# A two-layer diffusion backbone on one core: plain fp32 context products and modulation, and the first experts' low parts on VectorE

### What does this kernel compute?

```python
for i in range(DEPTH):                                    # 2 layers
    m  = (silu(c)     @ w_mod[i] + b_mod[i]).reshape(b, 6, D_MODEL)   # w_mod[i]: 1024 x 6144
    mc = (silu(c_ctx) @ w_mod[i] + b_mod[i]).reshape(6, D_MODEL)
    xn = _rmsnorm(h,  norm1_g[i]) * (1 + m[:, 1, None]) + m[:, 0, None]
    cn = _rmsnorm(hc, norm1_g[i]) * (1 + mc[1]) + mc[0]
    # layer 0: y, yc = scan and neighbourhood attention, from xn @ w_in and cn @ w_in
    # layer 1: y = grouped-query attention
    h = h + m[:, 2, None] * y
    # second norm, then experts:
    # _moe: a sigmoid router picks 2 of 32 experts for each token;
    #       hid = silu(x @ w_gate[e]) * (x @ w_up[e]);  out = hid @ w_down[e]
```

### Which lines change?

Four things change.

1. The modulation is plain fp32 from unsplit weights. A piece is now one block of 128 rows by 2048 columns. Four matmuls of 512 columns go to PSUM partitions 0, 32, 64 and 96, thus to four column groups of the array. The ring is nine raw buffers. The bias comes in eight DMAs of 12 KB, the values are stored in groups of 2048 columns, and the residual stream, the row statistics and the gains of the first norm are loaded and made inside this stage. The first `norm_stage` starts with them (`prepared=True`).
2. In the `xbc` product the context jobs are one plain fp32 matmul per 128-row block instead of three split ones, from the raw weights and from `xT`. A raw buffer is therefore refilled only when TensorE is done with its piece.
3. GpSimd's five subtractions in the router stage are gone. VectorE does them at the start of the expert stage.
4. The five loads that followed them in the router stage now stand at the head of SyncE's list in the expert stage.

```diff
@@ modulation_stage
-    product = Product(k, "mod", groups, rings(k, "mod", k.work_at, 4, k.work_at + 8192, 3, 2048), evacuate, load_bias, store)
+    CH, J, I = 512, 4, 2 * MOD // 2048
+    slots = [k.rw[:, 8 * D + a * 2048:8 * D + (a + 1) * 2048] for a in range(6)]
+    slots += [k.xt_r[:, a * 2048:(a + 1) * 2048] for a in range(3)]
+    rows = [k.r23[32 * j:32 * j + 2, 0:I * CH] for j in range(J)]
+    pieces = [(i, kk) for i in range(I) for kk in range(KD)]
...
+            for c in range(4, len(pieces)):
+                if c >= R:
+                    sp.wait_ge(used, J * (c - R + 1))
+                load(c)
+                if c == KD + R:
+                    store(0)
+                    sp.dma_start(k.h[:, 0:LT, :], io["x"][0].rearrange("(t p) d -> p t d", p=P)).then_inc(stream_in, 16)
...
+            for c, (i, kk) in enumerate(pieces):
+                pe.wait_ge(w_in[c % R], 16 * (c // R + 1))
+                if i >= 2 and kk == 0:
+                    pe.wait_ge(taken, J * (i - 1))
+                for j in range(J):
+                    pe.matmul(k.ps[32 * j:32 * j + 2, i % 2 * J + j, :], c_cols[:, kk:16:8],
+                              slots[c % R][:, j * CH:(j + 1) * CH], start=(kk == 0), stop=(kk == KD - 1)).then_inc(used, 1)
@@ product_stage
                 if c >= R:
                     sp.wait_ge(lo_ok, c - R + 1)
+                    if p.plain:
+                        whole_use(sp, c - R)
...
+                        if len(stat) == 1:
+                            mm = pe.matmul(bank(j), stat[0], move[0], start=start, stop=stop)
+                        else:
+                            mm = split_products(pe, bank(j), stat, move, start, stop)
@@ router_stage
-            for i in range(RAW, RAW + SPLIT):
-                sp.wait_ge(lo_g, i - RAW + 1)
-                load_piece(k, layer, r, sp, i, seq[i])
...
-            for i in range(SPLIT):
-                pool.wait_ge(hi_ok, i + 1)
-                pool.tensor_tensor(r["low"][i], r["raw"][i], r["high"][i].bitcast(F32), ALU.subtract).then_inc(lo_g, 1)
@@ experts_stage
-            for i in range(RAW + SPLIT, len(seq)):
+            for i in range(RAW, len(seq)):
                 wait_low(sp, i - RAW)
                 load_piece(k, layer, r, sp, i, seq[i])
...
+            low("wg", 0, 0)
+            low("wg", 0, 1)
+            low("wu", 0, 0)
             low_rows_T(0)
+            low("wu", 0, 1)
+            low("wg", 1, 0)
             low_rows_T(1)
```

More of the change, by code:

```diff
@@ L222, in _ @@
             act.activation(c_cols, k.ps[:, 7, 0:16], ACT.Silu).then_inc(silu_ok, 1)
-            act.wait_ge(silu_ok, 1)
-            act.activation(c_hi, c_cols, ACT.Copy).then_inc(hi_ok, 1)
+            act.wait_ge(stream_in, 32)
+            link = Chain(act, squared)
+            for t in range(NT):
+                link(act.activation(junk, k.h[:, t, :], ACT.Square, accum_out=stat[:, 0, t:t + 1]))
+            act.activation(stat[:, 1, :], stat[:, 0, :], ACT.Sqrt, bias=k.eps, scale=1.0 / D).then_inc(root, 1)
         @block.vector
         def _(dve):
-            dve.wait_ge(hi_ok, 1)
-            dve.tensor_tensor(c_lo, c_cols, c_hi.bitcast(F32), ALU.subtract)
-    product.run(load_stream)
+            dve.wait_ge(bias_in, 16 * 2 * J)
+            for i in range(I):
+                dve.wait_ge(used, J * KD * (i + 1))
+                for j in range(J):
+                    part = rows[j][:, i * CH:(i + 1) * CH]
+                    dve.tensor_tensor(part, k.ps[32 * j:32 * j + 2, i % 2 * J + j, :], part, ALU.add).then_inc(taken, 1)
+                if i == I - 2:
+                    dve.wait_ge(root, 1)
+                    dve.reciprocal(stat[:, 2, :], stat[:, 1, :])
+                    dve.wait_ge(gains_in, 16 * 5)
+                    for cond in range(2):
+                        dve.scalar_tensor_tensor(out=gains[:, cond, :], in0=gains[:, cond, :], scalar=1.0, in1=g,
+                                                 op0=ALU.add, op1=ALU.mult).then_inc(gain_ready, 1)
 class NormRows:
@@ L250, in norm_stage @@
 def norm_stage(k, src, tiles, g_row, mod, xT, scratch, rows_out=None, out=None, prefetch=None,
-               split=None, interleaved=False, rows=None, between=(), logits=None):
+               split=None, interleaved=False, rows=None, between=(), logits=None, prepared=False):
     nc = k.nc
@@ L288, in _ @@
         def _(sp):
-            if not rows:
+            if not rows and not prepared:
                 sp.dma_start(g, g_row.to_broadcast([P, D])).then_inc(g_in, 16)
-            if mod and not rows:
+            if mod and not rows and not prepared:
                 for cond in range(2):
@@ L314, in stats @@
                 act.activation(stat[:, 1, i:i + 1], stat[:, 0, i:i + 1], ACT.Sqrt, bias=k.eps, scale=1.0 / D).then_inc(root, 1)
-            for i in range(3 if turning else T):
+            for i in range(0 if prepared else 3 if turning else T):
                 stats(i)
@@ L319, in _ @@
                 for i, t in enumerate(tiles):
-                    if i + 3 < T:
+                    if i + 3 < T and not prepared:
                         stats(i + 3)
@@ L425, in __init__ @@
         self.loaded = 0
+        self.plain = False
     def slot(self, slots, c):
@@ L468, in free_slot, with whole_use @@
         if c >= S:
-            _, _, last, js = runs[c - S]
-            if last:
-                eng.wait_ge(prod, js[-1] + 1)
-            else:
-                eng.wait_ge(used, sum(1 for run in runs[:c - S + 1] if not run[2]))
+            whole_use(eng, c - S)
+    def whole_use(eng, c):
+        _, _, last, js = runs[c]
+        if last:
+            eng.wait_ge(prod, js[-1] + 1)
+        else:
+            eng.wait_ge(used, sum(1 for run in runs[:c + 1] if not run[2]))
     def split_and_take(which, eng, split):
@@ L581, in pieces_of, with channel_major_group @@
             for a in range(0, w.shape[0] // P, depth)]
-def channel_major_group(x, pieces, n_tiles, groups, dsts, dst_of):
+def channel_major_group(x, pieces, n_tiles, groups, dsts, dst_of, plain=None):
     jobs = []
@@ L589, in operands @@
             def operands(kk, w, ct=ct, a=a, b=b):
-                return [part_[:, ct * P:(ct + 1) * P] for part_ in w], [x_[:, kk, a:b] for x_ in x]
+                c = slice(ct * P, (ct + 1) * P)
+                if plain is not None and a == N_LAT:
+                    return [w[2][:, c]], [plain[:, kk, a:b]]
+                return [part_[:, c] for part_ in w[:2]], [x_[:, kk, a:b] for x_ in x]
             jobs.append(([P, b - a], operands, "vs"[len(jobs) % 2]))
```

141 lines of the change are left out of this document (79 added, 62 removed).

### What does the profiler show before the change?

One profiled execution on the slowest core, in us unless ns is written; L12 is line 12 of the kernel. 1 busy time (PEld: TensorE's weight loads), 2 busy tenths in 40 slices (PEclk: granted clock), 3 DMA queues, 4 the chain that ended last, 5 costly groups with the idle time before them and its releaser, 6 DMA issues. The chain is left out here.

```text
span 3141.8 us, 31642 instructions
## 1 busy us (share of the span) xinstructions
PE 2601.5 (83%) x12180; PEld 1989.4 (63%) x12180; DVE 1989.0 (63%) x2162; ACT 1552.8 (49%) x1757; POOL 804.5 (26%) x342
## 2 busy tenths in 40 slices
PE   6959878759997778569999998284997499999993
PEld 2338666547885446558888886273445388888882
DVE  6841587533224773768988775627664688887773
ACT  5631252221113552347777775323552177777772
POOL 0000055010001110235665553000000355655531
PEclk9969766879999889679999999596999599999996
DMA  8930021111224112449999994401001589999992
GB/s 306 368 113 22 23 91 51 54 54 67 88 54 77 16 11 94 178 164 382 370 368 381 372 372 187 181 28 40 1 1 64 188 323 356 367 379 370 359 351 99
DMA packets 167063, 578.74 MB, mean 184 GB/s; under 512 B 45044, under 2 KB 59996, under 8 KB 117756
## 3 DMA queue, kind: packets, MB, share of 16 engines
q1 hardware_dynamic: 147839, 555.65, 48.7%
q0 software_dynamic: 19072, 21.05, 2.0%
HBM read 579.13 MB, written 43.63 MB: 198 GB/s over the span
## 5 line engine op out<-in xcount | busy, mean ns | idle before, releaser
L1963 ACT ACTIVATE expert_parts<-expert_raw 128x2048 fp32r<-128x2048 f32 x374 | 714.3, 1921 | 150.3 <-PE ps L1797 150.0
L1856 DVE TENSOR_TENSOR expert_parts<-expert_raw,expert_parts 128x2048 fp32r<-128x2048 f32 x310 | 752.1, 2466 | 46.5 <-ACT expert_parts L1963 46.5
L1797 PE MATMUL ps<-expert_parts,expert_rows_T 128*128 128x512 f32 x3072 | 746.4, 398 | 4.7 <-DVE expert_rows_T L2015 4.7
L1797 PEld LDWEIGHTS ps<-expert_parts,expert_rows_T 128*128 128x128 f32 x3072 | 574.6, 189 | 140.4 <-DVE expert_rows_T L2015 5.5
L1797 PE MATMUL ps<-expert_parts,expert_hidden_T 128*128 128x512 f32 x1536 | 365.9, 394 | 7.5 <-issue 7.5
L1797 PEld LDWEIGHTS ps<-expert_parts,expert_hidden_T 128*128 128x128 f32 x1536 | 292.1, 190 | 70.9 <-issue 7.9
L1856 POOL TENSOR_TENSOR expert_parts<-expert_raw,expert_parts 128x2048 fp32r<-128x2048 f32 x64 | 304.8, 4762 | 22.4 <-ACT expert_parts L1963 20.6
L1819 POOL DMA_INDIRECT pairs<-expert_rows,misc x64 | 112.1, 1752 | 503.5 <-ACT expert_rows L1983 503.5
L1813 POOL DMA_INDIRECT expert_rows<-rows,misc x64 | 175.5, 2743 | 78.4 <-DVE misc L1698 36.7
L399 PE MATMUL ps<-const,work 128*128 128x128 f32 x224 | 53.5, 419 | 137.7 <-DVE work L373 92.5
L1797 PE MATMUL ps<-mod_parts,cond_parts 128*2 128x512 f32 x576 | 137.6, 402 | 17.9 <-DVE mod_parts L544 17.9
(11 more groups left out here) (342 smaller groups left out, 4581.5 us busy)
## 6 DMA issues: line engine op xcount, KB each, us to landing
expert_raw<-in_moe_w_gate_dram SPq DMA_DIRECT2D x128, 1024.0 KB, 6.9
expert_raw<-in_moe_w_up_dram SPq DMA_DIRECT2D x128, 1024.0 KB, 7.4
expert_raw<-in_moe_w_down_dram SPq DMA_DIRECT2D x128, 1024.0 KB, 8.1
mod_raw<-in_w_mod_dram SPq DMA_DIRECT2D x48, 1024.0 KB, 6.5
naqkv_raw<-in_ab_w_in_dram SPq DMA_DIRECT2D x24, 512.0 KB, 3.7
work<-pairs SPq DMA_DIRECT2D x20, 512.0 KB, 9.2
work<-cums SPq DMA_DIRECT2D x24, 384.0 KB, 4.4
work<-mods SPq DMA_DIRECT2D x12, 512.0 KB, 8.3
```

The costliest lines, as they stand in the source:

```text
L1797: mm = pe.matmul(out, stat[a], move[b], start=(first and i == 0), stop=(last and i == 2))
L1856: return eng.tensor_tensor(r["low"][i % SPLIT], r["raw"][i % RAW], r["high"][i % SPLIT].bitcast(F32), ALU.subtract)
L1963: act.activation(r["high"][i % SPLIT], r["raw"][i % RAW], ACT.Copy).then_inc(hi_ok, 1)
```

### What were the times without the change?

| | |
|---|---|
| median of 3 runs | 3143.61 us (3143.24 to 3146.08) |
| the profiled execution | 3143.55 us |
| its span from the first to the last instruction | 3141.8 us |
| PE busy | 2601.5 us (83%) |
| VectorE busy | 1989.0 us (63%) |
| ScalarE busy | 1552.8 us (49%) |
| GpSimd busy | 804.5 us (26%) |
| mean granted TensorE clock | 0.883 |

### What happened to the run time?

The changed kernel takes 3095.32 us, the median of 4 runs (3093.18 to 3097.77), against 3144.56 us for the kernel before (4 runs, 3143.24 to 3146.08). The forecast was 3090 us, range 3078 to 3107. The profiled execution took 3094.36 us, with a span of 3092.6 us, so 49.2 us less than the one of before.

A forecast was written before the change was run, and what follows sets the result against it. It took TensorE and DMA as both near their limit in modulation, VectorE as bound in routers, TensorE in projection and experts. Terms -24.1 - 1.0 + 6.7 - 42.5 + 7.2 = -53.7 us gave 3090 us, range 3078 to 3107.

The forecast's parts named there:

- Modulation, weights: Modulation: plain matmuls make the DMA the bound, 56.1 MB in 139.2 us, last piece at 149.6.
- The price of a piece: Modulation: a piece's eight TensorE records, two at a time, cost 1.72 us, under the DMA's 2.6.
- The rate: Modulation: weights stream at 403 GB/s, bounded by 365 and 420 GB/s.
- the small transfers: Modulation: small bias transfers add 2 us to the weight stream.
- The DMA rival: Modulation: longer rows gain nothing, the stream stays at 365 GB/s, 14.5 us more, 3104 us; chance 0.15.
- Modulation, end: Last modulation piece to the norm's first scaling: scaling at 158.1 instead of 182.18, -24.1 us.
- The reciprocals: First norm's later tiles: five reciprocals of 0.20 us each go, -1.0 us.
- Scan projection: Context jobs: a plain matmul is 0.07 us dearer than three split ones, 96 times, +6.7 us.
- The change of kind: Projection: switching between split and plain matmuls is unpriced; at another 0.3 us for each of 48, bound +20 us.
- Routers: Router stages: without GpSimd's subtractions VectorE's slow operations shorten, -21.1 us in layer 0, -21.4 in layer 1, together -42.5.
- Experts: Expert stages: three VectorE subtractions delay TensorE's first product, +3.6 us in each layer, +7.2.
- The loads: Expert stages: five moved loads fill a DMA hole; the rival that they are missed costs 28 us, 3118 us, chance 0.05.

The follow-up runs named there:

- e10: Changed kernel with a modulation piece's four matmuls in two places of the array instead of four; 3093.55 us, one run.
- e12: Changed kernel with modulation weights written in 2 KB rows and the ring cut to four slots; 3108.32 us, one run.
- e6: Changed kernel with padded modulation slots, so DMA writes rows of 2 KB instead of 8 KB, eight slots; 3100.51 us, one run.
- e3: Changed kernel with the scan projection's context jobs as three split matmuls again; 3088.19 us, ratio 0.9809.
- e4: Kernel before with only the five weight loads moved to the expert stage, GpSimd keeping its subtractions; 3149.41 us, one run.
- e8: Changed kernel with the router's bias loaded in the norm stage ahead of the router stage; 3095.13 us, one run.
- e1: Kernel before with the router and expert part of the change alone; 3113.97 us, ratio 0.9895.
- e7: Changed kernel with the first two low parts on VectorE at the end of the router stage; 3088.63 us, ratio 0.9814.

### Why was the prediction right, and where it was not?

**Modulation, weights: right bound, price and rate off.** That the DMA takes TensorE's place is right: TensorE waits for weights 0.56 us and more ahead of each piece. The price of a piece was taken as 1.72 us with two matmuls at a time. It is 1.04 us at the higher clock and 1.89 at the lower; e10's pairs, 0.43 us apart, have the 1.72 us that were taken. As said there, every price under 2.6 gives the same time, and e10 shows it. The rate was the mis-sized term: 403 GB/s taken, 416 to 422 measured, at their mean of 419 then 56.1 / 0.419 = 133.9 us for 139.2. The first scaling came 5.6 us earlier than forecast (152.54 for 158.1), and that is -5.3 for the rate, -1.0 for the stage's end (7.54 us from the last piece to the scaling, for 8.5), and +0.7 for what is left, the small transfers among it (145.00 - 8.4 - 133.9 = 2.7, for 2). The choice of 403 rested on expert stretches held back by TensorE; the better reading was that a stretch of pure weights goes at the best of them, 420. The reading of the share was wrong too: 1.02 at 365 GB/s was taken as two things near their limit, but e12 moves 398 GB/s in the same rows of 2 KB with the same four slots. TensorE was the bound, at 2.81 us a piece; the 2.71 us of the prediction lie between the last two pieces, for which ScalarE waits for the DMA.

**Modulation, what the gain is made of.** The -30.2 us are 16.3 in the modulation's end (168.76 to 152.44) and 13.9 in the norm stage (41.46 to 27.57), and the second comes from what was moved under the weights, not from plain products. In the first there is more than the exchange of TensorE for the DMA as the bound. TensorE's first modulation product came at 24.42 before, as VectorE waited for the bias until 22.07, and comes at 10.83 now, 13.6 us earlier; and the stream and the gains are now loaded within the same time. By an estimate from the earlier trace rows, split products with the bias out of VectorE's way could start at 11.00 + 1.91 + 2.2 = 15.1, so 9.3 of the 13.6 us might be had without plain fp32. No run tries that.

**The DMA rival** (no gain from longer rows, 3104 us) fell, and e6 puts a size to it: 2 KB rows give back 7.3 us. In the Trainium skill ("DMA: Bandwidth & Descriptors", Bandwidth) one core that streams alone reached 425 GB/s in transfers of 16 MB, and some 358 is each core's part when two stream; the 422 GB/s of the trace agree with the first.

**Modulation, end: right.** Matmuls to first addition 2.03 us (2.0), additions 2.84 (2.7), stores and the stage's end 2.67 (3.7). The reciprocals gave 0.6 us, for 1.0.

**Scan projection: right.** +6.75 us for +6.7, 0.29 us for four matmuls in the timeline, and e3 takes it back. The change of kind has no price that shows: 24 context jobs at 0.29 us are 7.0.

**Routers: mechanism right, layer 1 mis-sized.** Layer 0 gave 21.07 us for 21.1, and e4 shows the mechanism. Layer 1 gave 17.2 for 21.4. The step that failed is "In layer 1 GpSimd's five take 22.39 us and I put -21.4". VectorE had a wait of 3.20 us in this stage before, which no row of mine showed. It lay beside GpSimd's subtractions, so it cost nothing as long as they held VectorE until 2481.47. With these gone the wait for the bias, now 4.14 us, was next. 21.4 less 4.1 is 17.3. e8 takes the wait away and has 27.3 us, 21.2 less than before. The changed kernel's profiled execution had one of the longest of these waits; in e1 it was 2.36 and the stage gave 18.9.

**Experts: right.** First product 3.57 us later behind the barrier in both layers (3.6), the stages +3.7 and +4.4; e7 takes them back. The loads cost nothing (e4). The rest is the spread of a stage from one execution to the next: they have 601.6 to 603.5 us in all kernels with three late low parts.

**The sum.** -30.2 + 6.75 - 38.3 + 8.1 + 4.4 = -49.2 us. The forecast was 4.5 us too low: the modulation gave 5.1 more, layer 1's router 4.2 less, the experts cost 0.9 more, and 4.4 lie in stages that the change doesn't touch. They have both signs and partly cancel, so it is in part luck that the sum is this close.

### What carries over to other kernels?

When a stall is removed, go through the row of waits beside it on the same engine: a wait that is hidden under the stall, here 3.2 us for a tiny transfer queued behind megabytes, is what is left of the gain. A DMA share of 1.0 does not say that the stream is at its limit; its GB/s beside the best stretch with rows as long does. Plain fp32 from unsplit weights fits where the weights are used for a few columns and the stream can be the bound (the modulation, where it is a part of the -30 us that was not taken apart), and loses where TensorE bounds (projection, +6.7), so take such a change apart by stage.

### What did the runs show of the hardware beyond that?

- Four column groups overlap fully: eight records end 1.04 us after they began at full clock, where four in one place take 1.88 and eight 3.60 (seven steps of 0.43 and a record of 0.59). That is 3.5 times. The Trainium skill ("TensorE: Matmul & The Clock Gate", Part 3) has 2.38 times for three column tiles; the trace agrees with the direction and has more, with four.
- In e6 the granted clock reads 1.00 in the windows from 20 to 140 us, and yet a piece takes 1.89 us as at the lower level:

```profile
99.67 1.89 PE L263 MATMUL ps<-work,misc 128*2 128x512 f32 x8 [0.75 <-DMA work<-in_w_mod_dram]
```

  In e12, with the same matmuls, the clock reads 0.50 with the same 1.89 us. The length of the records is the safer witness. The trace of e6 has its first record of the clock at 154 us, those of the changed kernel and e12 at 15, so the 1.00 is likely a lack of records.
- Stages with identical code differ by up to 6 us between executions (layer 1's attention 209.0 to 214.7 us over the fourteen traces, layer 0's 222.6 to 226.8). The length goes with the granted clock of the stage. Layer 1's attention has 209.0 us at 0.97 (before), 210.6 at 0.96 (the changed kernel) and 214.7 at 0.94 (e12), and TensorE is busy 187.9, 189.2 and 193.2 us in it with the same matmuls, while VectorE is busy 129.9 in all three. So one trace of before carries an error of a few us in its sum, though the touched stages repeat to 1 or 2 us.
